# Feed-forward halves in two phases: all gate and up products first, hidden rows kept in device memory, then the down product accumulated over all 22 row blocks in eight PSUM banks per token chunk

## The chip, the cores and the metric

The kernel runs on 1 core of one Trainium2 chip. The metric is the device time of one execution in microseconds (us), lower is better. A core has five engines that run beside each other and meet by semaphores: TensorE (PE; its weight loads are listed apart as PEld), VectorE (DVE), ScalarE (ACT), GpSimd (POOL), and SyncE (SP), which here only issues DMA transfers. PSUM, where TensorE accumulates, has eight banks.

## The reference

One layer of a hybrid decoder on 1024 prompt tokens and 8 sample tokens (T = 1032 in all) of width D = 1024, all in float32. Two of its parts are the feed-forward halves that the change is about; F = 2816.

```python
def swiglu(h, wg, wu, wd):
    return (jax.nn.silu(h @ wg) * (h @ wu)) @ wd

def ffn_half(x, g, wg, wu, wd):
    return x + 0.5 * swiglu(rms_norm(x, g), wg, wu, wd)

def block(x, l, mix_fn):
    x = ffn_half(x, g_ffn1[l], w1_gate[l], w1_up[l], w1_down[l])
    u = rms_norm(x, g_mix[l])
    ...   # attention, pooling and memory branches, merged into x
    x = ffn_half(x, g_ffn2[l], w2_gate[l], w2_up[l], w2_down[l])
    return x, states
```

`rms_norm` multiplies a row by the reciprocal root of its mean square and by a gain. The outputs are the normed x and the new cache rows.

## The kernel before

Everything is kept transposed: x is a tile of 128 partitions by KD = 8 blocks by 1032 tokens. The tokens are cut into three chunks of 352, 352 and 328 (`CHUNKS`). Every float32 product is made from three matmuls of rounded parts (`product`, L434 to L439): high weights by high rows, low weights by high rows, high weights by low rows. So each weight tile and each activation tile has to be split: ACT copies it to the rounded high part, DVE subtracts that from the raw tile for the low part.

The stages follow each other: `load_tokens`, `ffn` ("ffn1"), `front` (input projection, attention, memory keys), `blend` (gates, branch outputs, merge), `ffn` ("ffn2") and `final`. Each stage has one block of instructions per engine, and all engines meet between the stages.

In `ffn` the hidden width is 22 blocks of 128 (FT), taken in 11 pairs (PAIRS). One pair is:

- six units (GU_UNITS: block t of the pair, chunk c) of 48 matmuls: 24 for the gate, 24 for the up product, into two of banks 0 to 3 in turn. DVE scales both by the row norms (L608, L610), ACT takes Silu (L553), DVE multiplies (L612), rounds (L613) and subtracts (L614) to get the two parts of the hidden rows;
- 24 down units (DOWN_UNITS: chunk c, output block o) of six matmuls (two row blocks by three), into banks 4 to 7 in turn. DVE adds half of each result to x (L627). A bank is used again four units later, on the semaphore `down_added`.

SP loads the weights ahead, one buffer each for gate (`stream.raw`), up (`raw_up`) and down (`raw_d`, 1 MB for the two row blocks). The gate and up weights of block t are replaced as soon as its three units are done (L119, L123; L543, L582), the down weights after unit 1 (L558, L620). The first ten pairs run in a hardware loop (`Fori`) on PE and ACT.

In ffn1 the last pair also prepares the norm of the next stage. As each piece of x is final, ACT squares it (L402) and makes its gained high part (L139), DVE makes the low part (L145), and POOL adds the squares (L407) for the first two chunks, DVE for the third. A matmul with the constant mean (L415, `tensor_mean`) sums them over the partitions, ACT takes the root (L420) and DVE the reciprocal (L425). For chunk 0 the root and reciprocal are made within the last pair. What is left over is handed to the next stage as a `Rest`: the parts of chunk 2 and the roots from chunk 1 on. There `rest.scalar` and `rest.vector` run ahead of that stage's own work, and PE waits for the roots before its first unit of chunk 2 (`Rest.tensor`). `front` gives its PE three banks (L813 is the wait for one of them), and DVE takes each result at L870, scaled by the norm.

## Time and profile before

| | |
|---|---|
| Median of 3 runs | 2605.3 us (2605.16 to 2605.95) |
| The profiled execution | 2608.53 us, of which the span from first to last instruction is 2606.8 us |
| PE busy | 2523.9 us, 97% of the span |
| DVE, ACT, POOL busy | 1239.1 us (48%), 557.6 us (21%), 129.0 us (5%) |
| Mean granted clock of TensorE | 0.982 of full speed |
| DMA | 172.66 MB, 66 GB/s over the span |

The profiled execution took 3.2 us more than the median of the runs. Its time, not the span alone, is what a change of the sum is set against. Matmuls overlap in the profile (one of 352 columns is shown as some 320 ns, and the next starts 160 ns later), so the pace is read from the starts of matmuls and from the length of a stretch with a known count, not from the busy time. A granted clock of 1.00 is the upper of TensorE's two levels (2.4 GHz), 0.50 the lower (1.2 GHz).

### The profile page before, as it was taken

What the parts mean: (1) busy time and instruction counts of PE and PEld (TensorE: products, weight loads), DVE (VectorE), ACT (ScalarE), POOL (GpSimd) and SP (SyncE); (2) the same over time, 40 slices, a digit from 0 to 9 for tenths busy, and PEclk for the clock granted to TensorE, in tenths of its full rate; (3) what the DMA queues carried; (4) which work ended last, traced back from release to release, by engine and by line L of the source; (5) the groups of instructions that cost most, each with busy time, mean ns of one, the idle gap of its engine ahead of it and who ended that gap; (6) DMA issues with size and microseconds to landing.
All of it is one profiled execution on the core that took longest, in us unless ns stands there. A gap on an engine that the chain in (4) does not pass through costs nothing. (4 is left out here: it accounts for less than half of the span.)

```text
span 2606.8 us, 39024 instructions
## 1 busy us (share of the span) xinstructions
PE 2523.9 (97%) x15959; PEld 2476.7 (95%) x15959; DVE 1239.1 (48%) x2248; ACT 557.6 (21%) x1056; POOL 129.0 (5%) x192
## 2 busy tenths in 40 slices
PE   7999999999998999999899799999899999999998
PEld 6999999999997899999899799989899999999997
DVE  6444444444454363444455534342644444444444
ACT  5111111111123232333322212132311111111112
POOL 0000000000011110001201100002000000000000
PEclk8999999999999998999999989999999999999999
DMA  4111111111002532112432612101211111111101
GB/s 165 34 47 48 48 48 48 48 48 48 32 1 83 189 122 83 46 60 70 119 126 88 170 57 106 41 33 49 81 49 48 48 48 48 48 48 48 48 0 74
DMA packets 108498, 172.66 MB, mean 66 GB/s; under 512 B 4822, under 2 KB 90070, under 8 KB 108025
## 3 DMA queue, kind: packets, MB, share of 16 engines
q1 hardware_dynamic: 95384, 119.33, 14.0%
q0 software_dynamic: 13024, 52.07, 6.1%
q8 instruction: 64, 1.05, 0.2%
q14 instruction: 26, 0.21, 0.0%
HBM read 149.79 MB, written 21.59 MB: 66 GB/s over the span
## 5 line engine op out<-in xcount | busy, mean ns | idle before, releaser
L437 PE MATMUL ps<-uh,stream_high 128*128 128x352 f32 (+1 forms) x2448 | 804.0, 328 | 23.6 <-DVEq L2034 9.1
L438 PE MATMUL ps<-uh,stream_low 128*128 128x352 f32 (+1 forms) x2448 | 791.5, 323 | 0.0
L439 PE MATMUL ps<-ul,stream_high 128*128 128x352 f32 (+1 forms) x2448 | 787.5, 322 | 0.0
L437 PEld LDWEIGHTS ps<-uh,stream_high 128*128 128x128 f32 x2448 | 467.3, 191 | 33.1 <-issue 24.5
L438 PEld LDWEIGHTS ps<-uh,stream_low 128*128 128x128 f32 x2448 | 467.0, 191 | 1.7 <-issue 1.0
L439 PEld LDWEIGHTS ps<-ul,stream_high 128*128 128x128 f32 x2448 | 467.5, 191 | 0.0
L437 PE MATMUL ps<-uh,ffn_up_h 128*128 128x352 f32 (+1 forms) x1056 | 338.8, 321 | 5.3 <-DVE ffn_up_l L582 5.3
L437 PE MATMUL ps<-ffn_hid_h,ffn_d_h 128*128 128x352 f32 (+1 forms) x1056 | 339.6, 322 | 3.3 <-DVE x L627 3.3
L438 PE MATMUL ps<-ffn_hid_h,ffn_d_l 128*128 128x352 f32 (+1 forms) x1056 | 340.1, 322 | 0.0
L439 PE MATMUL ps<-ffn_hid_l,ffn_d_h 128*128 128x352 f32 (+1 forms) x1056 | 338.4, 320 | 0.0
L438 PE MATMUL ps<-uh,ffn_up_l 128*128 128x352 f32 (+1 forms) x1056 | 338.0, 320 | 0.0
L608 DVE TENSOR_TENSOR ffn_silu<-ps,rstd 128x352 f32<-128x352 f32 x132 | 68.1, 516 | 567.5 <-PE ps L439 567.5
L439 PE MATMUL ps<-ul,ffn_up_h 128*128 128x352 f32 (+1 forms) x1056 | 336.3, 318 | 0.0
L553 ACT ACTIVATE ffn_silu<-ffn_silu 128x352 f32<-128x352 f32 x132 | 64.9, 492 | 1224.3 <-DVE ffn_silu L608 1224.3
L437 PEld LDWEIGHTS ps<-ffn_hid_h,ffn_d_h 128*128 128x128 f32 x1056 | 198.5, 188 | 6.7 <-DVE x L627 6.0
L437 PEld LDWEIGHTS ps<-uh,ffn_up_h 128*128 128x128 f32 x1056 | 198.6, 188 | 5.9 <-DVE ffn_up_l L582 5.9
L439 PEld LDWEIGHTS ps<-ffn_hid_l,ffn_d_h 128*128 128x128 f32 x1056 | 199.3, 189 | 0.0
L438 PEld LDWEIGHTS ps<-uh,ffn_up_l 128*128 128x128 f32 x1056 | 198.8, 188 | 0.0
L438 PEld LDWEIGHTS ps<-ffn_hid_h,ffn_d_l 128*128 128x128 f32 x1056 | 198.6, 188 | 0.2
L439 PEld LDWEIGHTS ps<-ul,ffn_up_h 128*128 128x128 f32 x1056 | 198.7, 188 | 0.0
L627 DVE SCALAR_TENSOR_TENSOR outer<-ps,outer 128x352 f32<-128x352 f32 (+1 forms) x264 | 131.3, 514 | 76.5 <-PE ps L439 75.8
L627 DVE SCALAR_TENSOR_TENSOR x<-ps,x 128x352 f32<-128x352 f32 (+1 forms) x264 | 131.2, 513 | 67.8 <-PE ps L439 67.2
(277 smaller groups left out, 2446.7 us busy)
## 6 DMA issues: line engine op xcount, KB each, us to landing
stream_raw<-in_w_in SPq DMA_DIRECT2D x25, 1024.0 KB, 5.3
stream_raw<-in_w_gate SPq DMA_DIRECT2D x22, 1024.0 KB, 5.2
ffn_raw_up<-in_w_up SPq DMA_DIRECT2D x22, 1024.0 KB, 7.2
ffn_raw_d<-in_w_down SPq DMA_DIRECT2D x22, 1024.0 KB, 4.8
front_beside<-in_cache_mem_kv POOLq DMA_DIRECT2D x16, 512.0 KB, 4.8
outer<-in_cache_win_kv POOLq DMA_DIRECT2D x6, 1024.0 KB
x_kept<-x POOLq DMA_DIRECT2D x1, 4128.0 KB, 19.1
outer<-x_kept POOLq DMA_DIRECT2D x1, 4128.0 KB, 12.5
```

What stands on the lines that cost most here:

```text
L437: pe.matmul(out, w_high, a_high, start=first, stop=False)
L438: pe.matmul(out, w_low, a_high, start=False, stop=False)
L439: return pe.matmul(out, w_high, a_low, start=False, stop=last)
L553: act.activation(silu[:, n % 2, width(c)], silu[:, n % 2, width(c)], ACT.Silu).then_inc(silu_done, 1)
L608: dve.tensor_tensor(gate, m.ps[:, 2 * (n % 2), width(c)], by, ALU.mult).then_inc(gate_scaled, 1)
L627: dve.scalar_tensor_tensor(m.x[:, o, chunk(c)], m.ps[:, 4 + n % 4, width(c)], 0.5, m.x[:, o, chunk(c)], ALU.mult, ALU.add).then_inc(down_a ...
```

## The change

`ffn` is cut in two phases. The first makes all 66 gate and up units without a down unit between them; DVE writes the hidden rows unrounded into a ring of four tiles (`hid`), and POOL stores each (176 KB) into a tensor in device memory. The second has 66 steps (DOWN_STEPS: chunk c by row block f). For each, SP loads one block of down weights (512 KB) and the hidden rows of that block and chunk (176 KB) into a ring of three; ACT rounds the rows, then the weights; DVE subtracts the rows, then the weights; and PE makes 24 matmuls, three for each of the eight output blocks o, each into bank o. Over the 22 blocks of a chunk the banks accumulate, and only then DVE adds them to x: 24 adds per half and not 264. The split parts have two buffers, so ACT may start step s when PE has finished step s-2. Steps 0 and 1 are split within the last pair. In return the down weights are loaded and split three times, once per chunk, and the hidden rows make a way out and back.

In ffn1 the norm work of chunk c is spread over the steps 2 to 9 of the next chunk; all three means are taken at the end, in banks 3, 5 and 6, and all three roots and reciprocals are left to the next stage. All loops of `ffn` are written out; PE executes as many matmuls as before.

```diff
--- before
+++ after
+HID_RING = 4
+DOWN_RING = 3
+DOWN_STEPS = NCH * FT
+ADDS = NCH * KD
...
+class Down:
...
+    def wait_step(self, engine, s):
+        c, f = divmod(s, FT)
+        if f == FT - 1:
+            engine.wait_ge(self.done, (c + 1) * KD)
+        else:
+            engine.wait_ge(self.step_done, s + 1 - c)
+    def load(self, sp, s):
+        c, f = divmod(s, FT)
+        if s >= DOWN_RING:
+            sp.wait_ge(self.ready, s - DOWN_RING + 1)
+        sp.dma_start(self.raw_d[:, s % DOWN_RING, :], self.w[:, f, :]).then_inc(self.arrived[s % DOWN_RING], 16)
+        n = f // 2 * GU_UNITS + f % 2 * NCH + c
+        sp.wait_ge(self.hid_stored[n % HID_RING], 16 * (n // HID_RING + 1))
+        sp.dma_start(self.raw_h[:, s % DOWN_RING, width(c)], self.hid[:, f, chunk(c)]
+                     ).then_inc(self.arrived[s % DOWN_RING], 16)
+    def scalar(self, act, s):
+        c = s // FT
+        act.wait_ge(self.arrived[s % DOWN_RING], 32 * (s // DOWN_RING + 1))
+        if s >= 2:
+            self.wait_step(act, s - 2)
+        act.activation(self.h_h[s % 2][:, width(c)], self.raw_h[:, s % DOWN_RING, width(c)], ACT.Copy).then_inc(self.rounded, 1)
+        act.activation(self.d_h[s % 2][:, :], self.raw_d[:, s % DOWN_RING, :], ACT.Copy).then_inc(self.rounded, 1)
+    def vector(self, dve, s):
+        c = s // FT
+        dve.wait_ge(self.rounded, 2 * s + 1)
+        dve.tensor_tensor(self.h_l[s % 2][:, width(c)], self.raw_h[:, s % DOWN_RING, width(c)],
+                          self.h_h[s % 2][:, width(c)].bitcast(F32), ALU.subtract)
+        dve.wait_ge(self.rounded, 2 * s + 2)
+        dve.tensor_tensor(self.d_l[s % 2][:, :], self.raw_d[:, s % DOWN_RING, :], self.d_h[s % 2][:, :].bitcast(F32),
+                          ALU.subtract).then_inc(self.ready, 1)
+    def tensor(self, pe, s, hid_done):
+        c, f = divmod(s, FT)
+        pe.wait_ge(self.ready, s + 1)
+        for o in range(KD):
+            if f == 0 and c == 0 and o == 0:
+                pe.wait_ge(hid_done, PAIRS * GU_UNITS)
+            if f == 0 and c:
+                pe.wait_ge(self.added, (c - 1) * KD + o + 1)
+            last = product(pe, self.m.ps[:, o, width(c)], self.d_h[s % 2][:, o * P:(o + 1) * P],
+                           self.d_l[s % 2][:, o * P:(o + 1) * P], self.h_h[s % 2][:, width(c)],
+                           self.h_l[s % 2][:, width(c)], f == 0, f == FT - 1)
+            if f == FT - 1:
+                last.then_inc(self.done, 1)
+        if f < FT - 1:
+            last.then_inc(self.step_done, 1)
+    def add(self, dve, n):
+        c, o = divmod(n, KD)
+        dve.wait_ge(self.done, n + 1)
+        dve.scalar_tensor_tensor(self.m.x[:, o, chunk(c)], self.m.ps[:, o, width(c)], 0.5, self.m.x[:, o, chunk(c)],
+                                 ALU.mult, ALU.add).then_inc(self.added, 1)
...
-        norm = Norm(st, m, next_norm, (0, 3, 6)) if next_norm is not None else None
+        norm = Norm(st, m, next_norm, (3, 5, 6)) if next_norm is not None else None
...
         @block.sync
...
             load_up(0)
-            load_d(0)
-            with sp.Fori(1, PAIRS) as i:
-                stream.load(sp, base + i, wg, lambda i: i * (2 * P), i)
-                sp.wait_ge(up_split, i * 2)
+            for i in range(1, PAIRS):
+                stream.load(sp, base + i, wg, i * 2 * P)
                 load_up(i)
-                sp.wait_ge(d_split, i)
-                load_d(i)
             if then is not None:
                 stream.load(sp, base + PAIRS, *then)
+            for s in range(DOWN_STEPS):
+                down.load(sp, s)
...
         @block.tensor
...
-                    rest.tensor(pe, c)
-                    pe.wait_ge(hid_done, i * GU_UNITS + (n + 1))
+                    if i == 0:
+                        rest.tensor(pe, c)
+                    if i * GU_UNITS + n >= 2:
+                        pe.wait_ge(hid_done, i * GU_UNITS + n - 1)
...
-                pe.wait_ge(d_split, i + 1)
-                for n in range(DOWN_UNITS):
-                    c, o = divmod(n, KD)
-                    if o == 0:
-                        pe.wait_ge(hid_done, i * GU_UNITS + (NCH + c + 3))
-                    pe.wait_ge(down_added, i * DOWN_UNITS + (n + 1))
-                    for t in range(2):
-                        last = product(pe, m.ps[:, 4 + n % 4, width(c)], d_h[:, t, o * P:(o + 1) * P],
-                                       d_l[:, t, o * P:(o + 1) * P], hid_h[:, t, chunk(c)], hid_l[:, t, chunk(c)],
-                                       t == 0, t == 1)
-                    last.then_inc(down_done, 1)
-                    if last_pair and norm and c and o == 5:
-                        norm.tensor_mean(pe, c - 1, c * KD)
-            with pe.Fori(0, LAST) as i:
-                pair(i, False)
-            pair(LAST, True)
+            for i in range(PAIRS):
+                pair(i)
+            for s in range(DOWN_STEPS):
+                down.tensor(pe, s, hid_done)
             if norm:
-                norm.tensor_mean(pe, NCH - 1, DOWN_UNITS)
+                for c in range(NCH):
+                    pe.wait_ge(down.added, LATE + norm.banks[c] + 1)
+                    norm.tensor_mean(pe, c, (c + 1) * KD)
...
         @block.scalar
...
+                    if not more and n in (1, 3):
+                        down.scalar(act, n // 2)
...
+            def normed(n):
+                c, o = divmod(n, KD)
+                act.wait_ge(down.added, n + 1)
+                norm.scalar_square(act, n, n % 2, m.x[:, o, chunk(c)], c)
+                if n < LATE:
+                    norm.parts.scalar_high(act, o, c)
+            for s in range(DOWN_STEPS):
+                c, f = divmod(s, FT)
+                if s >= 2:
+                    down.scalar(act, s)
+                if norm and c and 2 <= f < 2 + KD:
+                    normed((c - 1) * KD + f - 2)
...
-                    if c == 1 and o == 6:
-                        norm.scalar_root(act, 0)
+            if norm:
+                for n in range(LATE, ADDS):
+                    normed(n)
...
         @block.vector
...
-                    order.then_wait(dve.tensor_copy(hid_h[:, t, chunk(c)], hid))
-                    dve.tensor_tensor(hid_l[:, t, chunk(c)], hid, hid_h[:, t, chunk(c)].bitcast(F32),
-                                      ALU.subtract).then_inc(hid_done, 1)
+                    if u >= HID_RING:
+                        dve.wait_ge(hid_stored[slot], 16 * (u // HID_RING))
+                    order.then_wait(dve.tensor_tensor(out, m.ps[:, 2 * (n % 2) + 1, width(c)], by, ALU.mult))
+                    dve.wait_ge(silu_done, u + 1)
+                    dve.tensor_tensor(out, gate, out, ALU.mult).then_inc(hid_done, 1)
+                    if not more and n in (1, 3):
+                        down.vector(dve, n // 2)
...
-                for n in range(DOWN_UNITS):
-                    c, o = divmod(n, KD)
-                    dve.wait_ge(down_done, i * DOWN_UNITS + (n + 1))
-                    dve.scalar_tensor_tensor(m.x[:, o, chunk(c)], m.ps[:, 4 + n % 4, width(c)], 0.5, m.x[:, o, chunk(c)],
-                                             ALU.mult, ALU.add).then_inc(down_added, 1)
-                    if n == KD - 1 and (more or not norm):
-                        low(i, 1, more)
-                    if not more and norm:
-                        if n == 0:
-                            low(i, 1, more)
-                        elif n <= LATE:
-                            next_low(n - 1)
-                        if n > LATE:
-                            norm.add(dve, n - 1, (n - 1) % 2, NCH - 1)
-                        if c == 1 and o == 7:
-                            norm.vector_invert(dve, 0)
...
+            for s in range(DOWN_STEPS):
+                c, f = divmod(s, FT)
+                if s >= 2:
+                    down.vector(dve, s)
+                if f == 0 and c:
+                    for o in range(KD):
+                        down.add(dve, (c - 1) * KD + o)
+                if norm and c and 2 <= f < 2 + KD:
+                    n = (c - 1) * KD + f - 2
+                    norm.parts.vector_low(dve, n + 1, f - 2, c - 1)
+            for o in range(KD):
+                down.add(dve, LATE + o)
+                if norm and o:
+                    norm.add(dve, LATE + o - 1, (LATE + o - 1) % 2, NCH - 1)
             if norm:
-                norm.add(dve, DOWN_UNITS - 1, (DOWN_UNITS - 1) % 2, NCH - 1)
-        if norm:
-            @block.gpsimd
-            def _(gp):
+                norm.add(dve, ADDS - 1, (ADDS - 1) % 2, NCH - 1)
+        @block.gpsimd
+        def _(gp):
+            for u in range(PAIRS * GU_UNITS):
+                i, n = divmod(u, GU_UNITS)
+                t, c = divmod(n, NCH)
+                gp.wait_ge(hid_done, u + 1)
+                gp.dma_start(hid_out[:, 2 * i + t, chunk(c)], hid[:, u % HID_RING, width(c)]
+                             ).then_inc(hid_stored[u % HID_RING], 16)
...
-    return Rest(norm.parts, NCH - 1, norm, 1) if norm else None
+    return Rest(norm.parts, NCH - 1, norm, 0) if norm else None
```


Three places of the order of instructions, before and after.

TensorE of ffn1, where the pair's last gate and up unit ends and the first down matmuls stand, before (`hid_h`, `hid_l` and `d_h`, `d_l` are the high and low parts of hidden rows and down weights):

```order
L439 MATMUL ps<-ul,ffn1_up_h1 128x328
L523 ISA [waits ffn1_hid_done,ffn1_d_split]
L437 MATMUL ps<-ffn1_hid_h,ffn1_d_h 128x352 [waits ffn1_down_added]
L438 MATMUL ps<-ffn1_hid_h,ffn1_d_l 128x352
L439 MATMUL ps<-ffn1_hid_l,ffn1_d_h 128x352
```

and now, at the one such place of ffn1 (step 0), and at step 1 and the start of chunk 1:

```order
L442 MATMUL ps<-ul,ffn1_up_h1 128x328
L440 MATMUL ps<-ffn1_h_h0,ffn1_d_h0 128x352 [waits ffn1_hid_done,ffn1_down_ready]
L441 MATMUL ps<-ffn1_h_h0,ffn1_d_l0 128x352
...
L440 MATMUL ps<-ffn1_h_h1,ffn1_d_h1 128x352 [waits ffn1_down_ready]
...
L440 MATMUL ps<-ffn1_h_h0,ffn1_d_h0 128x352 [waits ffn1_down_added,ffn1_down_ready]
```

The first down matmul now uses a bank of the gate products and waits for the hidden rows of the very last unit; before, the down units had banks of their own and began with chunk 0, whose rows had long been made.

VectorE of ffn1, in the down units of the last pair before:

```order
L627 SCALAR_TENSOR_TENSOR x<-ps,x 128x352 [waits ffn1_down_done]
L145 SCALAR_TENSOR_TENSOR ul<-x,gain,uh 128x352 [waits ffn1_part_high]
L627 SCALAR_TENSOR_TENSOR x<-ps,x 128x352 [waits ffn1_down_done]
```

and now, where chunk 0 ends and chunk 1 begins:

```order
L496 TENSOR_TENSOR ffn_h_l<-ffn_raw_h,ffn_h_h 128x352 [waits ffn1_down_rounded]
L499 TENSOR_TENSOR ffn_d_l<-ffn_raw_d,ffn_d_h 128x1024 [waits ffn1_down_rounded]
L521 SCALAR_TENSOR_TENSOR x<-ps,x 128x352 [waits ffn1_down_done] x8
L496 TENSOR_TENSOR ffn_h_l<-ffn_raw_h,ffn_h_h 128x352 [waits ffn1_down_rounded]
L499 TENSOR_TENSOR ffn_d_l<-ffn_raw_d,ffn_d_h 128x1024 [waits ffn1_down_rounded]
L496 TENSOR_TENSOR ffn_h_l<-ffn_raw_h,ffn_h_h 128x352 [waits ffn1_down_rounded]
```

The low parts of the norm no longer alternate with single adds; eight adds in a row stand between the split of one step and that of the next.

ScalarE at the start of `front`, before:

```order
L139 ACTIVATE uh<-x,gain 128x328 x8
L420 ACTIVATE rstd<-ps,eps 128x352 [waits ffn1_meaned]
L420 ACTIVATE rstd<-ps,eps 128x328 [waits ffn1_meaned]
```

and now:

```order
L139 ACTIVATE uh<-x,gain 128x328 x8
L420 ACT_TABLE_LOAD
L420 ACTIVATE rstd<-ps,eps 128x352 [waits ffn1_meaned] x2
L420 ACTIVATE rstd<-ps,eps 128x328 [waits ffn1_meaned]
```

The load of the root's table and one more root moved here from the last pair of ffn1.

## Rows read from the trace of the kernel before

**Rows 1.** The page's first part: busy time and share of the span.
```profile
PE 2523.9 (97%) x15959; PEld 2476.7 (95%) x15959; DVE 1239.1 (48%) x2248; ACT 557.6 (21%) x1056; POOL 129.0 (5%) x192
```

**Rows 2.** Windows: stretch: length, busy per engine (count), PEclk, DMA share, GB/s.
```profile
153.44:176.24 22.80, 22.80 (x146) 22.80 (x145) 15.75 (x30) 3.66 (x4) 0.00 (x0) 1.00 0.29 92
176.24:221.50 45.26, 45.26 (x291) 45.26 (x289) 16.70 (x29) 6.18 (x8) 0.00 (x0) 1.00 0.06 23
765.98:796.10 30.12, 26.77 (x150) 23.09 (x148) 28.67 (x50) 21.38 (x42) 15.48 (x16) 1.00 0.00 1
```

**Rows 3.** Timeline of PE, end of a pair's gate units: start, duration, instruction.
```profile
289.41 0.31 PE L439 MATMUL ps<-ul,ffn_up_h 128*128 128x328 f32 x1
289.56 0.33 PE L437 MATMUL ps<-ffn_hid_h,ffn_d_h 128*128 128x352 f32 x1
```

**Rows 4.** Timeline of DVE at the same place: scale, then multiply.
```profile
289.76 0.50 DVE L608 TENSOR_TENSOR ffn_silu<-ps,rstd 128x328 f32<-128x328 f32 x1 [4.58 <-PE ps L439]
...
290.87 0.50 DVE L612 TENSOR_TENSOR ffn_up<-ffn_silu,ffn_up 128x328 f32<-128x328 f32 x1 [0.21 <-ACT ffn_silu L553]
```

**Rows 5.** Timeline, first up weights of ffn1: ACT to DVE to PE.
```profile
41.31 1.06 ACT L543 ACTIVATE ffn_up_h<-ffn_raw_up 128x1024 fp32r<-128x1024 f32 x1 [6.42 <-DMA ffn_raw_up<-in_w_up]
...
42.40 1.23 DVE L582 TENSOR_TENSOR ffn_up_l<-ffn_raw_up,ffn_up_h 128x1024 fp32r<-128x1024 f32 x1 [7.66 <-ACT ffn_up_h L543]
...
43.68 0.43 PE L437 MATMUL ps<-uh,ffn_up_h 128*128 128x352 f32 x1 [2.37 <-DVE ffn_up_l L582]
```

**Rows 6.** Timeline in blend: PE's last matmul, ACT released by it.
```profile
1344.65 0.31 PE L439 MATMUL ps<-blend_late_l,blend_o_h 128*128 128x328 f32 x1
...
1345.06 0.63 ACT L1928 ACTIVATE blend_o_h<-blend_raw_o 128x512 fp32r<-128x512 f32 x1 [3.65 <-PE ps L439]
```

**Rows 7.** Groups by form: ACT's unscaled copy of 352 columns.
```profile
L1933 ACT ACTIVATE uh<-blend_mix 128x352 fp32r<-128x352 f32 x16 | 6.5, 482 | 0.0
```

**Rows 8.** Page part 6, loads: each 1 MB; a window with a fuller queue.
```profile
ffn_raw_d<-in_w_down SPq DMA_DIRECT2D x22, 1024.0 KB, 4.8
...
40.90:43.80 2.90, 0.53 (x4) 0.24 (x3) 1.40 (x2) 2.49 (x5) 0.00 (x0) 1.00 1.04 380
```

**Rows 9.** Timeline of DVE: four adds out of PSUM in a row.
```profile
300.21 1.81 DVE L627 SCALAR_TENSOR_TENSOR x<-ps,x 128x352 f32<-128x352 f32 x4
```

**Rows 10.** Timeline, last pair of ffn1: POOL's add, DVE beside it, DVE alone.
```profile
773.67 0.95 POOL L407 TENSOR_TENSOR ffn_ssum<-ffn_ssum,ffn_sq 128x352 f32<-128x352 f32 x1 [0.24 <-ACT ffn_sq L402]
...
774.18 0.83 DVE L145 SCALAR_TENSOR_TENSOR ul<-x,gain,uh 128x352 fp32r<-128x352 f32 x1
...
791.64 0.57 DVE L145 SCALAR_TENSOR_TENSOR ul<-x,gain,uh 128x352 fp32r<-128x352 f32 x1
```

**Rows 11.** Timeline, end of ffn1 and start of front.
```profile
795.93 0.31 PE L439 MATMUL ps<-ffn_hid_l,ffn_d_h 128*128 128x328 f32 x1
...
798.62 0.82 PE L415 MATMUL ps<-ffn_ssum,mean 128*128 128x328 f32 x2 [2.37 <-DVE ffn_ssum L407]
800.74 0.63 PE L437 MATMUL ps<-uh,stream_high 128*128 128x352 f32 x1 [1.30 <-DVEq L813]
...
797.03 0.49 DVE L627 SCALAR_TENSOR_TENSOR x<-ps,x 128x328 f32<-128x328 f32 x1
```

**Rows 12.** Timeline, roots, reciprocals and the third take in front.
```profile
787.14 1.28 ACT L420 ACT_TABLE_LOAD   x1
...
804.26 0.95 ACT L420 ACTIVATE rstd<-ps,eps 128x352 f32<-128x352 f32 x2
...
804.94 4.59 DVE L425 RECIPROCAL rstd<-rstd 128x352 f32<-128x352 f32 x2
...
813.67 0.50 DVE L870 TENSOR_TENSOR outer<-ps,rstd 128x328 f32<-128x328 f32 x1 [1.67 <-PE ps L439]
```

**Rows 13.** Windows with idle PE ahead, or a lower clock.
```profile
788.20:791.80 3.60, 0.34 (x4) 0.07 (x2) 2.78 (x3) 1.68 (x5) 0.93 (x1) 1.00 0.00 0
...
800.20:803.60 3.40, 2.86 (x10) 2.89 (x11) 2.43 (x6) 3.03 (x7) 1.80 (x2) 0.50 0.52 154
```

102 lines of the change are left out of this document (40 added, 62 removed).

## Prediction

> **What bounds the kernel now.** I read the busy shares first: PE is busy for 97% of the span [rows 1], so only time on PE counts. Then the windows by stage. A pair's 288 gate and up matmuls fill 45.26 us and its 144 down matmuls 22.80 us, PE busy in all of both at full clock [rows 2]; the other 19 ordinary pairs read alike. That is 0.1571 us and 0.1584 us per matmul. There is no stall to take out of these pairs. The one exception is the last pair of ffn1: its down units take 30.12 us and PE is busy for 26.77 of them, since DVE is busy for 28.67 with adds and the norm's low parts in turn [rows 2]. So the change can win in that pair, in the pace of the down matmuls, and nowhere else in the halves; what it adds decides the sign.
>
> **Gate and up phase: 0.** It issues the same matmuls. DVE loses the rounding and subtraction per unit, but waits for PE there anyway. POOL's 132 stores run where POOL had nothing to do in the halves, and each ring tile comes up again four units (about 30 us) later. The weight loads now have 45 us per pair where they had 68, and they are issued when the split frees the buffer; the next one is needed three units (23 us) later, and 1 MB lands in 4.8 us [rows 8]. The branches of the loops cost nothing that shows: the stretches on either side leave no gap [rows 2].
>
> **Last pair of ffn1: -7.3 us.** The alternation of adds and low parts goes. 30.12 - 22.80 = 7.3 [rows 2].
>
> **Passage to phase two: +1.9 in each half, +3.9.** The first down matmul waits for the hidden rows of the last unit. Before, it followed the last gate matmul after 0.15 us, at 289.56 [rows 3], while the multiply of that unit ended at 290.87 + 0.50 = 291.37 [rows 4]. PE would now start at about 291.42, with the 0.05 between DVE's end and PE's start of [rows 5]. That is 1.86 late; the first matmul after a wait is 0.1 longer (0.43 against 0.33 [rows 5, 3]).
>
> **Does the split keep up with PE?** One step is 24 matmuls: 3.87 us for 352 columns, 3.63 for 328 (a mean step of 24 x 0.1584 = 3.80, shared out by the widths). Step s may be split once step s-2 is done. Counted from the first matmul of step s-1: ACT starts 0.41 after the previous matmul's start [rows 6], that is 0.26 after this point. Then the rows' copy 0.48 [rows 7], the weights' copy 1.06, 0.03 to DVE, the subtraction 1.23, 0.05 to PE [rows 5]; the subtraction of the rows lies beside the weights' copy. Sum 3.11. The weight load of step s goes ahead of its matmul by one matmul, so it is due at 3.71 or 3.48. The slack is 0.6 and 0.37 us: no stall in an ordinary step, but a thin cover for 132 of them.
>
> The loads have a ring of three. The slot of step s comes free with the split of step s-3, some 8.8 us before ACT needs it (8.3 in the narrow chunk); 1 MB lands in 4.8, and 688 KB per 3.6 us is 196 GB/s, where a filled queue moved 380 [rows 8]. Taken as 0.
>
> **Beside the norm (ffn1, 16 steps): 0, at worst +1.** POOL adds squares again. The row shows DVE's low part at 0.83 us while POOL's add ran, 0.57 alone [rows 10]: 0.26 more, under the slack of 0.37, so I take 0. Were DVE slowed in proportion to the overlap (0.26 in 0.44 shared; here up to 0.76 shared), the subtraction would be 0.45 longer and each of eight narrow steps late by about 0.1. The Trainium skill, "SBUF — State Buffer", section "SBUF: two separate sides", has it that VectorE with two inputs from SBUF and GpSimd share one port pair, that the first to start holds it for its whole instruction, and that the other waits. By that rule the sum would hold 0 here, and POOL would be late instead of DVE.
>
> **Chunk ends: +1.5 in each half, +3.0.** At the first step of chunks 1 and 2 DVE makes eight adds between two splits. From the first matmul of the old chunk's last step: that step's successor is split at 3.06, the adds take 8 x 0.45 [rows 9] to 6.7, then the rows' subtraction 0.5 and the weights' 1.23 to 8.4. PE has finished two steps at 7.74, and at 7.50 where the second is narrow. Stalls of 0.7 and 0.9 with 0.1 each for the restart: 1.8. Neighbouring DVE rows overlap by about 0.1 (four adds of 0.53 in 1.81), at three joints of each, hence 1.5. The banks themselves are free in time: the adds keep 0.45 each and PE needs 0.48 (0.45) per bank.
>
> **End of ffn1 and start of front: +1.9 and +0.2.** The last eight adds alternate with the norm's adds on DVE at the old pitch of 0.82 us while PE makes an output block in 0.45. The first add may start 0.7 after the last step's start, the last one 7 x 0.82 later, at 6.45, and the mean follows an add by 798.62 - 797.03 = 1.59 [rows 11]: at 8.04. PE's last matmul starts at 3.47, so the gap is 4.57, where it was 798.62 - 795.93 = 2.69. The other two means fall into it. In front ACT loads the root's table (1.28) after 804.26, and DVE makes three reciprocals of 2.3 in place of two [rows 12]: the first take could start at about 813.0 and free its bank at 813.5. PE wants that bank when its third unit is done, at about 813.3 (the third take waited for PE until 813.67 [rows 12]). So 0.2.
>
> **Pace of the down matmuls: 0, within 4.1 either way.** Now every three matmuls change the bank where six did, and a step has one semaphore where every six matmuls had two. The nearest row is the old down phase, 0.1584. If the gate phase's 0.1571 held, 3168 matmuls would give back 4.1; if the extra 0.0013 came from the change of bank it would double, +4.1.
>
> **End of ffn2: 0.** Eight adds follow PE at 0.45 each, as before.
>
> **Sum:** -7.3 + 3.9 + 3.0 + 1.9 + 0.2 = +1.7 us. The profiled execution took 2608.5 and would become 2610.2; its time stands 3.2 above the median of the runs, so on the median 2605.3 becomes 2607.0. A measurement of this kernel tells about 0.2%, 5.2 us, from no change.
>
> **Rivals.**
> *The split falls behind (slower, 2620).* Everything on the chain from PE's end of step s-2 to the ready weights was measured in quiet places; now SP, ACT, DVE and the queue meet in each step. It decides from 0.4 to 0.6 us more than worked out: a row of loads landing late, or ACT and DVE slower beside them. A step that is late by 0.1 stalls PE every second time, and 0.1 more goes for the restart: 66 x 0.2 = 13 us. For it: the thin slack. Against it: it takes a miss of a sixth of the chain, and the loads have twice their time. 0.16.
>
> *The clock falls (slower, 2616).* A stretch of 3.4 us at clock 0.50 came after the idle end of ffn1 [rows 13]; its ten matmuls filled 2.86 us, 0.29 each where 0.16 is the rule, so it cost about 1.4 us. The change adds six waits (two passages, four chunk ends) and lengthens that idle end: six such stretches are 8.5 us, 2616. Against it: 3.57 us of idle PE around 790 left the clock at 1.00 [rows 13], and the new waits are under 2 us. The Trainium skill, "TensorE: Matmul & The Clock Gate", section "A second HAM failure mode: psum-queue depth-cycling", speaks against the change: it tells of a kernel that cycled its PSUM banks each iteration, idled briefly between groups, and whose clock went up and down for it. The old down units cycled four banks at 1.00 [rows 2], so the trace does not bear it out so far. 0.06.
>
> *The pace is slower (2611).* The bank change is what costs; a little over the bound of no change. 0.08.
>
> *The pace is the gate phase's, and the start of each half gains (faster, 2600).* The first up weights no longer share the queue with a down load, and PE stands until they are split; ACT waited 6.42 us for them [rows 5]. With 4.1 from the pace and up to 1 at each start, less the sum, 2601; 2600 with chunk ends hidden in part. 0.12.
>
> *As worked out*, 2603 to 2610 around 2607.0: 0.58.
>
> **Numbers.** The likeliest is the forecast, 2607.0. The range 2600 to 2619 takes in the pace both ways, one more fall of the clock, and the first half of the late split; some 0.15 is left out. Faster by over 0.2%: 0.12. Slower by over 0.2%: 0.16 + 0.06 + 0.06 of the slow pace = 0.28. Within 0.2%: 0.60.
>
> **What would show it.** Right: phase two of 66 steps in about 251 us plus some 1.5; a PE gap of 1.9 before step 0; PE waits for DVE's weights only at the second steps of chunks 1 and 2; the last mean 4.6 after the last down matmul; the last pair's 7 us gone. Wrong: PE waits for DVE in ordinary steps, ACT waits for DMA in phase two, a clock below 1.00 there, or a matmul pace outside 0.157 to 0.160.

## The result, and the profile after

The changed kernel took 2598.3 us in the median of 11 runs (2595.4 to 2601.6), the kernel before 2605.2 beside it on the same chip (11 runs, 2602.3 to 2607.9). The ratio is 0.9975, with a 95% interval of 0.9965 to 0.9984: faster by 6.9 us. The forecast was 2607.0 with a range of 2600 to 2619. It named the wrong sign, and the time lies 1.7 us below the range.

Both profiled executions can be set against each other, 2608.5 before and 2599.4 after. PE makes the same 15,959 matmuls in the same order of stages, so the start of the n-th matmul of one trace can be subtracted from that of the other. This table is worked out in that way, up to the last matmul; the last column is after minus before. Four of the six mean matmuls stood within ffn1 before and stand behind it now. So the second row counts the 4752 matmuls from its first on, before with these four among them; from the first to the last of ffn1's own matmuls it is 760.25 and 752.26, a difference of -8.0, and the third row's is then +1.8.

| stretch | before | after | difference |
|---|---|---|---|
| to the first matmul of ffn1 | 35.69 | 35.15 | -0.5 |
| ffn1, 4752 matmuls | 759.80 | 752.41 | -7.4 |
| means, front, blend | 1035.46 | 1036.68 | +1.2 |
| ffn2, 4752 matmuls | 754.81 | 753.42 | -1.4 |
| final | 13.91 | 12.87 | -1.0 |

First the busy shares of the changed kernel's page, with three windows of ffn1 (a gate pair, wide steps and narrow steps of phase two; wide is 352 columns, narrow 328), then the waits inside phase two (waiting engine, tile and line, what it waited for: us in total, times, longest).

```profile
PE 2517.6 (97%) x15959; PEld 2470.4 (95%) x15959; DVE 1079.0 (42%) x1746; ACT 682.8 (26%) x1280; POOL 210.7 (8%) x324
...
175.14:220.40 45.26, 45.26 (x291) 45.26 (x290) 13.46 (x22) 6.76 (x10) 3.25 (x6) 1.00 0.21 71
546.86:615.62 68.76, 68.76 (x434) 68.76 (x434) 31.52 (x36) 26.06 (x36) 0.00 (x0) 1.00 0.55 185
722.86:780.32 57.46, 57.46 (x386) 57.46 (x385) 34.05 (x38) 27.19 (x42) 8.12 (x6) 1.00 0.53 182
```

```profile
ACT ffn_h_h L490 <- PE ps L442: 136.6, 64, 4.0
DVE ffn_h_l L496 <- ACT ffn_h_h L490: 78.8, 62, 3.3
...
PE ps L440 <- DVE ffn_hid L670: 1.8, 1, 1.8
...
PE ps L440 <- DVE ffn_d_l L499: 0.7, 2, 0.4
```

Read the windows first. A gate pair takes 45.26 us as before [rows 2]. The second window is 18 wide steps of chunk 0, 432 matmuls: 0.1592 us each. The third is 16 narrow ones, 384 matmuls: 0.1496. In the kernel before, by the starts of matmuls in the same way, a wide down matmul took 0.1616 and a narrow one 0.1519; their mean is the 0.1584 of the prediction. **The down matmuls run faster than both bounds that the prediction had drawn.** PE is busy in all of each window and the clock is 1.00, so this isn't a stall that went away. Then the waits: PE waits for the split at two of 66 steps only, ACT never for a transfer. The split keeps up.

The passage to phase two, as timelines of PE and DVE (start, duration, instruction, and in brackets the idle time before it with its releaser):

```profile
537.02 0.31 PE L442 MATMUL ps<-ul,ffn_up_h 128*128 128x328 f32 x1
539.13 0.40 PE L440 MATMUL ps<-ffn_h_h,ffn_d_h 128*128 128x352 f32 x1 [1.80 <-DVE ffn_hid L670]
```

```profile
538.48 0.50 DVE L670 TENSOR_TENSOR ffn_hid<-ffn_silu,ffn_hid 128x328 f32<-128x328 f32 x1 [0.21 <-ACT ffn_silu L618]
```

From start to start 2.11 us, where 0.15 stood [rows 3]: the 1.96 of the prediction. The end of chunk 0, on DVE and PE:

```profile
621.20 1.22 DVE L499 TENSOR_TENSOR ffn_d_l<-ffn_raw_d,ffn_d_h 128x1024 fp32r<-128x1024 f32 x1 [0.43 <-ACT ffn_d_h L491]
622.34 3.53 DVE L521 SCALAR_TENSOR_TENSOR x<-ps,x 128x352 f32<-128x352 f32 x8
625.79 0.51 DVE L496 TENSOR_TENSOR ffn_h_l<-ffn_raw_h,ffn_h_h 128x352 fp32r<-128x352 f32 x1
626.22 1.22 DVE L499 TENSOR_TENSOR ffn_d_l<-ffn_raw_d,ffn_d_h 128x1024 fp32r<-128x1024 f32 x1
...
626.94 0.32 PE L442 MATMUL ps<-ffn_h_l,ffn_d_h 128*128 128x352 f32 x1
627.49 0.43 PE L440 MATMUL ps<-ffn_h_h,ffn_d_h 128*128 128x352 f32 x1 [0.23 <-DVE ffn_d_l L499]
```

Eight adds in a row, then the split of step 23, and PE stands from 627.10, where the next matmul was due, to 627.49. At the end of chunk 1 it is 0.59. With 0.1 for each restart a half loses 1.2 here.

The end of ffn1, PE and DVE, then the clock there:

```profile
787.41 0.31 PE L442 MATMUL ps<-ffn_h_l,ffn_d_h 128*128 128x328 f32 x1
...
791.80 1.43 PE L415 MATMUL ps<-ffn_ssum,mean 128*128 128x328 f32 x2 [1.91 <-DVE ffn_ssum L407]
794.57 0.63 PE L440 MATMUL ps<-uh,stream_high 128*128 128x352 f32 x1 [1.34 <-DVEq L869]
...
800.09 6.98 DVE L425 RECIPROCAL rstd<-rstd 128x352 f32<-128x352 f32 x3 [1.23 <-ACT rstd L420]
```

```profile
791.10:794.50 3.40, 1.43 (x2) 0.50 (x2) 0.50 (x1) 0.12 (x2) 0.00 (x0) 0.50 0.00 0
794.50:798.00 3.50, 3.43 (x12) 3.46 (x13) 3.00 (x7) 3.50 (x8) 1.66 (x2) 0.52 0.74 224
```

The last mean comes 4.39 after the last down matmul (2.69 before [rows 11]). The clock is at its lower level from 791.1 to 798, twice as long as before [rows 13], but half of that lies on the idle stretch. From the last down matmul to front's first it is 7.16, where 4.81 stood [rows 11]; 0.6 of the 2.35 are the four mean matmuls that moved here, so the end costs 1.75 more than before. Front then loses another 0.75, by the starts of its first 97 matmuls: 0.2 while the clock is lower, 0.28 at the bank that waits for the third reciprocal, and 0.28 at a later matmul (L1441) that waits for DVE.

### The profile page after: what moved, and what is told of

It is laid out like the page before. It is cut to its first block and busy times, and to the rows that moved or that the text cites. A ratio compares the mean times of both kernels' runs of the same rounds, so it can differ in the third digit from the quotient of the medians.

```text
span 2597.6 us, 37078 instructions
## 1 busy us (share of the span) xinstructions
PE 2517.6 (97%) x15959; PEld 2470.4 (95%) x15959; DVE 1079.0 (42%) x1746; ACT 682.8 (26%) x1280; POOL 210.7 (8%) x324
## 5 line engine op out<-in xcount | busy, mean ns | idle before, releaser
L440 PE MATMUL ps<-ffn_h_h,ffn_d_h 128*128 128x352 f32 (+1 forms) x1056 | 336.9, 319 | 4.9 <-DVE ffn_hid L670 3.6
L442 PE MATMUL ps<-ffn_h_l,ffn_d_h 128*128 128x352 f32 (+1 forms) x1056 | 336.3, 318 | 0.0
L441 PE MATMUL ps<-ffn_h_h,ffn_d_l 128*128 128x352 f32 (+1 forms) x1056 | 336.1, 318 | 0.0
L440 PEld LDWEIGHTS ps<-ffn_h_h,ffn_d_h 128*128 128x128 f32 x1056 | 198.5, 188 | 6.5 <-issue 4.1
L442 PEld LDWEIGHTS ps<-ffn_h_l,ffn_d_h 128*128 128x128 f32 x1056 | 198.5, 188 | 0.0
L441 PEld LDWEIGHTS ps<-ffn_h_h,ffn_d_l 128*128 128x128 f32 x1056 | 198.4, 188 | 0.0
L499 DVE TENSOR_TENSOR ffn_d_l<-ffn_raw_d,ffn_d_h 128x1024 fp32r<-128x1024 f32 x132 | 161.7, 1225 | 54.9 <-ACT ffn_d_h L491 54.9
L704 POOL DMA_DIRECT2D ffn_hid_out<-ffn_hid x132 | 71.6, 543 | 976.2 <-DVE ffn_hid L670 976.2
```

The lines of the kernel that those rows point to most:

```text
L440: pe.matmul(out, w_high, a_high, start=first, stop=False)
L441: pe.matmul(out, w_low, a_high, start=False, stop=False)
L442: return pe.matmul(out, w_high, a_low, start=False, stop=last)
L499: dve.tensor_tensor(self.d_l[s % 2][:, :], self.raw_d[:, s % DOWN_RING, :], self.d_h[s % 2][:, :].bitcast(F32), ALU.subtract).then_inc(sel ...
L704: gp.dma_start(hid_out[:, 2 * i + t, chunk(c)], hid[:, u % HID_RING, width(c)]).then_inc(hid_stored[u % HID_RING], 16)
```

## The experiments

Theory and rivals stood on the pace of the down matmuls first, since it is the term that failed: from the loop that is no longer there (L), from fewer waits and signals (S), from the order in which banks are changed (B, later O), or from where the rows lie in SBUF (A). C and R, in later expectations, stand for chance: a rhythm that PE falls into whatever the place.

### The loop, the waits, the banks

**p1_loops_written_out**, the kernel before:

```diff
-            with pe.Fori(0, LAST) as i:
-                pair(i, False)
+            for i in range(LAST):
+                pair(i, False)
```

> The kernel before, with PE's hardware loop over the ten pairs of each half written out, nothing else. The down matmuls of the kernel before start 0.1616 us apart (352 columns) and 0.1519 (328), those of the changed kernel 0.1592 and 0.1498; over 3168 matmuls of both halves that is some 7 us. Theory L (the loop: waits against register values, two semaphore instructions for every six matmuls): the down pace falls to 0.159 and 0.150 and the time by 7, to about 2598. Theory B (three matmuls to a bank in place of six): the down pace stays at 0.1616 and 0.1519, the time within 1 of the kernel before. Theory S (a wait and a signal for every six matmuls, in whatever form): as B.

Measured: 2607.7 against 2607.4 of the kernel before (1.0004, 0.9995 to 1.0014), wide 0.1616, narrow 0.1519. L is out.

**p2_before_six_fewer_waits**, the kernel before:

```diff
-                    pe.wait_ge(down_added, i * DOWN_UNITS + (n + 1))
+                    if o % 2 == 0:
+                        pe.wait_ge(down_added, i * DOWN_UNITS + (n + 2))
...
-                    last.then_inc(down_done, 1)
+                    if o % 2:
+                        last.then_inc(down_done, 2)
```

> The kernel before, loops kept; in the down units PE waits for a free bank and signals once for two units (12 matmuls) in place of once for six matmuls; order of matmuls and banks as before. Theory S: half of the semaphore work goes, the down pace at 352 columns falls by half of the difference or more, to 0.1604 or below, and the time by 3 to 4. Theory L: much the same, since half of the register waits go. Theory B: 0.1616 stays, time unchanged. In the last pair of ffn1, where DVE bounds, the coarser signals may add up to 0.5.

**p3_before_three**, the same and:

```diff
+                        for t in range(2):
+                            for b in range(2):
+                                last = product(pe, m.ps[:, 4 + (n + b) % 4, width(c)],
+                                               d_h[:, t, (o + b) * P:(o + b + 1) * P],
```

> The kernel before, loops kept, waits and signals once for 12 matmuls as in the run before this one, and within the 12 the bank changes after every three matmuls (row block 0 of two output blocks, then row block 1 of both) and not after six. Theory B: the down pace falls to 0.1592 at 352 columns and 0.1498 at 328, the time by about 7 to 2598, and the run with fewer waits alone shows none of it. Theories L and S: the pace is that of the run with fewer waits, whatever it is; the order adds nothing.

Measured: 2618.7 (1.0046, 1.0032 to 1.0060) and 2617.3 (1.0037, 1.0023 to 1.0052). Both are slower because PE stops once in each pair: after eight adds DVE makes a weight split, and the coarser signal no longer covers it. From one unit's last matmul to the next unit's first it is 0.62 us there. I had named the risk for the last pair only. Left and right of that stop the pace can be read: with fewer waits it is the old one to the third digit (0.1611 to 0.1622 in each group of 12 wide matmuls, 0.1519 narrow), so S is out. With three matmuls to a bank the narrow ones fall to 0.1500 and the wide ones stay (0.1610 to 0.1619).

**p4_after_bank_each**, the changed kernel, two output blocks in turn:

```diff
+            for j, (w, r) in enumerate(((h, rows), (l, rows), (h, rest))):
+                for b in range(2):
+                    last = pe.matmul(self.m.ps[:, o + b, width(c)], w[:, (o + b) * P:(o + b + 1) * P], r,
+                                     start=f == 0 and j == 0, stop=f == FT - 1 and j == 2)
```

> The changed kernel, with the matmuls of phase two in another order: two output blocks in turn, so that the bank changes after every matmul and not after three; weights are loaded as often. Theory B, read as the fewer matmuls in a row into a bank the faster: the pace of phase two falls below 0.1592 at 352 columns, to 0.157 or so, and the time by 3 to 7. Theories L and S: the pace stays at 0.1592, time within 1 of the changed kernel. At chunk ends PE asks for two banks at once, which may add 0.3 at each of four places.

Measured: 2602.2 (0.9981, 0.9970 to 0.9992), wide 0.1593, narrow 0.1498: the pace of the changed kernel. B as a rule is out; for the narrow matmuls of the kernel before, p3 shows that the order has a part. One thing in the trace of the changed kernel was left unexplained by all three: its steps alternate, 3.84 and 3.80 us, all through chunks 0 and 1, though the same code issues them. Even and odd steps differ in their buffers only.

### The place of the rows

The rows' tiles are 1408 bytes long, 5.5 times 256. So the second tile of each part begins 128 bytes off the first, counted within 256; the weight tiles, 4096 long, all begin alike. Places below are given in bytes within 256 from the weights' place, high part and low part: even steps stand at 0, 0 and odd ones at 128, 128.

**a1_rows_all_as_odd** and **a2_rows_all_as_even**, the changed kernel (the first line in a1 alone):

```diff
+        self.gap = st.sbuf("gap", [P, 96])
-        self.h_h = [st.sbuf(f"h_h{n}", [P, CH], F32R) for n in range(2)]
-        self.h_l = [st.sbuf(f"h_l{n}", [P, CH], F32R) for n in range(2)]
+        self.h_h = [st.sbuf(f"h_h{n}", [P, 384], F32R) for n in range(2)]
+        self.gap2 = st.sbuf("gap2", [P, 64])
+        self.h_l = [st.sbuf(f"h_l{n}", [P, 384], F32R) for n in range(2)]
```

> The changed kernel; only the places in SBUF of the four tiles of rounded hidden rows move, so that all lie at the offset (within 256 bytes) that those of the odd steps had. In the changed kernel the even steps of chunks 0 and 1 take 3.84 us and the odd ones 3.80; the two sets of buffers are written by the same code and differ in where they lie (0 and 128 bytes within 256 for the rows; the weights alike). Theory A (where the rows lie sets the pace): even and odd steps both take 3.80, phase two is 0.9 shorter per half, the time 1.8 less than the changed kernel. Theory O (the order of banks and signals, not the place): 3.84 and 3.80 stay, time unchanged within 1.

> As the run before this one, but all four tiles lie as those of the even steps did. Theory A: all steps of chunks 0 and 1 take 3.84, phase two is 0.9 longer per half, the time 1.8 more than the changed kernel. Theory O: 3.84 and 3.80 stay.

Measured: a1 2603.6 (0.9986, 0.9973 to 0.9999), a2 2600.1 (0.9973, 0.9962 to 0.9984). The alternation is gone in both, as only A has it. In a2 every wide step takes 3.87 in ffn1 and 3.84 in ffn2, where A had 3.84 in both. In a1 they take 3.80, but not in chunk 0 of ffn1. Windows of 18 steps each of a1, chunk 0 and chunk 1 of ffn1:

```profile
547.14:619.14 72.00, 72.00 (x434) 72.00 (x433) 31.53 (x36) 26.09 (x36) 0.00 (x0) 1.00 0.53 177
642.68:711.08 68.40, 68.40 (x434) 68.40 (x433) 38.63 (x45) 30.38 (x46) 8.00 (x5) 1.00 0.55 186
```

The same tiles, the same order, PE busy throughout at full clock: 4.00 us a step, then 3.80. The change falls on the chunk end, where PE waited. So place moves the pace, and each of these two places had two: 3.80 and 4.00 at 128, 128, and 3.84 and 3.87 at 0, 0. The wait at the chunk end didn't change the 3.87 of a2.

**a3_before_rows_aligned** and **a4_before_rows_aligned_three**, the kernel before and p3:

```diff
+        gap = st.sbuf("gap", [P, 40])
...
+        gap2 = st.sbuf("gap2", [P, 96])
-        hid_h = st.sbuf("hid_h", [P, 2, T], F32R)
-        hid_l = st.sbuf("hid_l", [P, 2, T], F32R)
+        hid_h = st.sbuf("hid_h", [P, 2, NCH * 384], F32R)
+        gap3 = st.sbuf("gap3", [P, 64])
+        hid_l = st.sbuf("hid_l", [P, 2, NCH * 384], F32R)
```

> The kernel before; only the hidden rows move: each piece of 352 or 328 columns of the high and the low part begins at 128 bytes within 256, as the rows of the odd steps do in the changed kernel, where before its pieces began at several offsets (0, 32, 64, 128 and others). Order, banks, waits and signals stay. Theory A: the down matmuls of 352 columns fall from 0.1616 us to 0.159 or below, those of 328 from 0.1519 to 0.150, and the time by up to 7, to about 2600. Theory O: both stay and so does the time, within 1.

> The kernel before with both: rows moved as in the run before this one, and the order of the run with three matmuls to a bank (which took the 328-column matmuls to 0.1500 and left those of 352 at 0.1615, and stalls 0.57 once per pair for its coarser signals, 11 in all). Theory A with O for the narrow chunk: 352 falls to 0.159, 328 stays at 0.150, the down phase of a pair is 22.8 + 0.57 - 0.33 = 23.0 us. Theory A alone: 352 as in the run before this one. If neither place nor order nor both bring 0.159 at 352 columns, the cause is in what else the phases differ by (accumulation over 66 matmuls in place of six).

Measured: 2618.1 (1.0041, 1.0025 to 1.0057) and 2623.7 (1.0063, 1.0039 to 1.0087). The pace moved, which O doesn't allow, but to the other side of what A had: 96 wide matmuls of a3 in 16.00, 0.1667 each in every pair. (The first gap moves the weights as well, by 160 bytes.) In a4 they begin at 0.1667 too. After the one stop in each pair they go on at 0.158 in 16 of 20 pairs and at 0.1667 in the other four. Two pairs of ffn1, each with 60 wide matmuls ahead of the stop and the last 18 behind it:

```profile
291.09:301.09 10.00, 10.00 (x62) 10.00 (x61) 6.82 (x14) 3.66 (x4) 0.00 (x0) 1.00 0.00 0
304.49:307.34 2.85, 2.85 (x20) 2.85 (x19) 0.96 (x2) 0.00 (x0) 0.00 (x0) 1.00 1.09 367
428.66:438.66 10.00, 10.00 (x63) 10.00 (x62) 6.82 (x14) 3.66 (x4) 0.00 (x0) 1.00 0.00 0
442.09:445.09 3.00, 3.00 (x19) 3.00 (x19) 0.96 (x2) 0.00 (x0) 0.00 (x0) 1.00 1.04 355
```

Place 128, 128 again, and again two paces. They are those of a1: 24 matmuls at 0.1667 are 4.00 and at 0.1583 they are 3.80. A stop of PE stood between them, but not every stop changed the pace.

**s1_places**, the changed kernel, each pair of steps at another place:

```diff
+    def rows(self, tile, s):
+        first = PLACES[self.half][s // 2][0 if tile is self.h_h else 1] // 4
+        return tile[s % 2][:, first:first + CHUNKS[s // FT][1]]
```

> The changed kernel; the tiles of rounded hidden rows are 512 bytes longer, and each pair of steps begins its high and its low rows at another of eight offsets (0 to 448 bytes, in steps of 64) against the weight tiles: 44 combinations of two steps each over the wide chunks of both halves, 22 in the narrow ones. Same matmuls, same order, same banks. Theory A (where the rows lie sets the pace): steps differ with the offsets, between 3.80 us or less and 4.00 at 352 columns, and 384 with 128 and 0 with 256, which stood alone in earlier runs at 3.80 and 3.84 to 3.87, read alike here. Theory C (chance: the engine falls into one of several rhythms after a stall, whatever the place): steps keep the rhythm over changes of offset. The time is within 5 of the changed kernel either way.

Measured: 2608.65 us, one run. The step times follow the table of offsets at once, also where neighbours differ much, so C falls as the general rule. Two steps each, of ffn1, at 128, 128; at 128, 64; at 128, 256:

```profile
609.78:617.38 7.60, 7.60 (x50) 7.60 (x49) 3.50 (x4) 2.90 (x4) 0.00 (x0) 1.00 0.55 185
571.13:579.02 7.89, 7.89 (x50) 7.89 (x49) 3.50 (x4) 2.90 (x4) 0.00 (x0) 1.00 0.56 179
648.56:656.35 7.79, 7.79 (x50) 7.79 (x49) 5.93 (x7) 4.63 (x8) 3.20 (x2) 1.00 0.55 181
```

Of the 44 wide combinations (second step of each, two that followed a chunk end left out):

| wide step, us | combinations | examples: high, low (offsets within 512) |
|---|---|---|
| 3.80 | 3 | 128, 128; 384, 128; 384, 384 |
| 3.84 to 3.85 | 25 | 0, 0; 64, 64; 192, 192; 0, 256; 64, 320 |
| 3.86 to 3.89 | 13 | 256, 256; 192, 128; 128, 0; 128, 256 |
| 3.95 | 1 | 128, 64 |

A narrow step took 3.57 where high and low part stood 128 apart within 256, 3.63 or 3.64 where they stood alike, and 3.68 at the worst. In a2, at 0, 256, they stood alike too and took 3.57.

The offset within 256 bytes doesn't fix the step: 0, 0 took 3.84 and 256, 256 took 3.87, and 128, 64 took 3.95 where 128, 320 took 3.84. Either the offset within 512 counts, or more places than 128, 128 have several paces, as the 3.84 and 3.87 of a2 at 0, 256 would have it. The runs don't tell these apart.

**a5_before_other_place**, the kernel before, with places read from that table:

```diff
+        gap = st.sbuf("gap", [P, 16])
+        hid_h = st.sbuf("hid_h", [P, 2, NCH * 384], F32R)
+        hid_l = st.sbuf("hid_l", [P, 2, NCH * 384], F32R)
+        def part(c, late=0):
+            first = 384 * c + (late if c == NCH - 1 else 0)
+            return slice(first, first + CHUNKS[c][1])
```

> The kernel before; only the hidden rows move, to places that the table of steps read well for both widths: all pieces of 352 columns begin 64 bytes (within 256) after the place of the weights, in high and low part alike (0.1600 us per matmul in that table), and the pieces of 328 columns at 64 in the high and 192 in the low part (0.149). Order, banks, waits and signals stay those of the kernel before. Theory A (the place alone sets the pace, in any order of matmuls): 0.1616 becomes 0.1600 and 0.1519 becomes 0.149, a pair's down phase 22.5 in place of 22.8, the 22 pairs 6.6 less: 2599, 0.9975 against the kernel before. Theory AO (place and order together set it, so the table holds only for its own order): the pace moves, but to other values; the earlier placement of this kernel went to 0.1667 where the table has 0.1583.

Measured: 2599.25 (0.9977, 0.9966 to 0.9987). Its wide and narrow down units of one pair:

```profile
287.62:302.98 15.36, 15.36 (x99) 15.36 (x98) 11.73 (x22) 3.66 (x4) 0.00 (x0) 1.00 0.30 97
302.98:310.12 7.14, 7.14 (x49) 7.14 (x49) 4.02 (x8) 0.00 (x0) 0.00 (x0) 1.00 0.26 84
```

96 matmuls in 15.36 are 0.1600, 48 in 7.14 are 0.149, together 22.50 where 22.81 stood. **This run shows that the place alone is enough to move the pace by nearly as much as the change did**: the weights lie where they lay, and only the hidden rows moved. At equal places the old order and the new one also have equal paces. Wide at 64, 64: 0.1600 here and 3.84 a step in s1. Wide at 128, 128: 0.1667 and 0.1583 in a3 and a4, 4.00 and 3.80 a step in a1. Narrow at 128, 128: 0.1516 in a3, 3.64 a step in a1.

That the time is the changed kernel's too proves less, since its rows lie elsewhere. Of its 7.4 us, 5.1 are in wide matmuls, which a new order of banks left alone in p3; of the theories tried only the place remains there. What else runs beside PE was not tried, and the gate pairs of b2 and v4 below differ by something of that kind. The other 2.3 are in narrow ones, which that order took to 0.1500 with the rows where they were, so place and order both stand there. No run put the rows at their old places in the new order.

### The joints

A joint is a place where two phases or two chunks meet.

**t1_three_joints**, the changed kernel (edits 1 and 2; edit 3 issues the weights of steps 0 and 1 right after `load_up(0)`):

```diff
-        for o in range(KD):
-            if f == 0 and c == 0 and o == 0:
-                pe.wait_ge(hid_done, PAIRS * GU_UNITS)
+        for o in ((4, 5, 6, 7, 0, 1, 2, 3) if s == 0 else range(KD)):
+            if s == 0 and o in (0, 2):
+                pe.wait_ge(hid_done, PAIRS * GU_UNITS - 1 + o // 2)
...
+                if f == 0 and c:
+                    for o in range(2):
+                        down.add(dve, (c - 1) * KD + o)
                 if s >= 2:
                     down.vector(dve, s)
```

> The changed kernel with three joints altered, each read at its own place in the trace. (1) Step 0 takes its output blocks in the order 4 to 7, then 0 to 3, so that only banks 0 and up wait for the last unit's rows: theory (the 1.96 us before step 0 is the wait for banks 0 to 3, not for data) the gap goes to 0.15 and each half gains 1.9; rival (step 0 waits for its split weights or rows) it stays. (2) DVE makes two of the eight adds of a chunk end before the split of the first step and six after it: the stalls of 0.4 and 0.6 at the second steps of chunks 1 and 2 go, 1.2 less per half with restarts. (3) Weights of steps 0 and 1 are loaded at the very start of each half, as the down weights were in the kernel before: if these shared the queue with the first up weights and that was the gain of the start, the first pair of ffn2 gets 0.9 longer again, that of ffn1 0.2. Sum against the changed kernel: -3.8 - 2.4 + 1.1 = -5.1 us, 0.9955 against the kernel before.

Measured: 2593.5 (0.9945, 0.9932 to 0.9959). The passage:

```profile
536.76 0.31 PE L442 MATMUL ps<-ul,ffn_up_h 128*128 128x328 f32 x1
536.91 0.32 PE L440 MATMUL ps<-ffn_h_h,ffn_d_h 128*128 128x352 f32 x1
```

No wait in either half: it was for the banks of the last gate units and not for data, since step 0 now begins with banks 4 to 7. The signal that frees a bank comes with L670, though L668 was the last to read it. The last gate pair takes 45.26 and not 47.21. Phase two is 1.16 shorter in ffn1 and 1.09 in ffn2, with no wait of PE left in it. Edit 3 was to cost 0.9 in ffn2 and cost nothing (first pair 49.28, in the changed kernel 49.48). With the loads early or late, the first pair of a half took 49.0 to 50.4 us in the eleven traces that I had by then, that of ffn2 in p1 49.35 where the kernel before had 50.38. So the late loads don't explain the gain of the start. Over all 19 kernels the first pair of ffn2 took 50.2 to 50.4 in three of the nine with the old down phases, and at most 49.5 in the ten others; whether the old order makes the long one likelier stays open.

### What the lever gives

**v2_down_placed** (joints 1 and 2, wide rows at 128, 128, narrow ones at 0, 128) and **v1_placed** (also the normed rows chunk by chunk):

```diff
+def place(k, c):
+    first = CHUNKS[c][0] * KD + k * CHUNKS[c][1]
+    return slice(first, first + CHUNKS[c][1])
...
-        m.uh = sb("uh", [P, KD, T], F32R)
-        m.ul = sb("ul", [P, KD, T], F32R)
+        m.uh = sb("uh", [P, KD * T], F32R)
+        m.ul = sb("ul", [P, KD * T], F32R)
```

> The changed kernel with the two joints that gave (output blocks 4 to 7 first in step 0; two of the eight adds before the split at chunk ends; no early loads), and the hidden rows of phase two at the best places of the table: wide rows 128 bytes after the weights in both parts (3.80 per step), narrow ones at 0 and 128 (3.57). Theory A: 22 steps per half fall from 3.84 to 3.80 and the 20 or so narrow ones from 3.59 to 3.57, 1.3 per half, 2.6 in all beside the 6 of the joints: 2590, 0.9940 against the kernel before. Against it: one run with these places fell into a rhythm of 4.00 per step for chunk 0 of ffn1, which would cost 4.

> As the run before this one, and the normed rows that the gate and up, front and blend products read lie chunk by chunk (for each chunk its eight blocks of 352 or 328 columns one behind the other) and not block by block with a pitch of 1032 columns: wide blocks then begin at 0 and 128 bytes within 256 from the weights in turn, where before they began at eight offsets. Theory A: the gate phase's wide matmuls fall from 0.1607 to (0.1600 + 0.1583) / 2 = 0.1592, 2112 of them per half, 3.2 per half; 6.4 in all and a few more from front and blend: 2583, 0.9913. Theory AO: another value, either side.

Measured: v2 2608.5 (1.0008, 0.9998 to 1.0019), v1 2595.8 (0.9963, 0.9950 to 0.9976). In both all wide steps took 4.00. PE doesn't stop at passage or chunk end there, and none of the eight wide chunks went over to 3.80. It costs 44 x 0.18 x 2 = 16 us. The gate pair of v1 fell to 44.91 all the same:

```profile
173.98:218.88 44.90, 44.90 (x290) 44.90 (x289) 13.45 (x22) 6.74 (x10) 3.24 (x6) 1.00 0.21 71
```

**v3_placed_stable** and **b1_before_all_placed**: wide rows as in the changed kernel, narrow ones 128 apart, normed rows chunk by chunk with their narrow low part 128 bytes later (which moves every weight tile by 128 too); the second is the kernel before with a5's and these places.

> The changed kernel with the two joints; wide rows of phase two as in the changed kernel (even and odd steps at 0 and at 128 bytes within 256 from the weights, 3.84 and 3.80), so not at 128 in both, which fell to 4.00; narrow rows with high and low part 128 bytes apart (3.57 in every step seen so far); normed rows chunk by chunk as in the run before (45.25 to 44.91 per gate pair), their narrow low part moved by 128 bytes as well (0.1499 to 0.149). Theory A: joints -6.2, narrow steps -0.6 per half, gate pairs 11 x (0.34 + 0.10) = -4.8 per half, together -17 against the changed kernel: 2581, 0.991 against the kernel before; with front and blend a little lower. Theory R (rhythms that nothing but a try tells): wide steps at 4.00 again, or the gate phase above 45.25.

> The kernel before, with the places alone: hidden rows as in the run that gave 0.9977, normed rows as in the run beside this one. Its phases, loads, waits and loops stay. Theory A: 22 down phases of 22.50 and 22 gate phases of 44.81: -6.6 and -9.6: 2589, 0.994. What is left between this and the run beside it, some 8 us, is then what the change and its joints give apart from the pace: the last pair of ffn1 (-7.3), the chunk ends and the later means (+2 to +4), and half of the joints' gain. Theory R: as beside.

Measured: v3 2586.7 (0.9919, 0.9902 to 0.9936), b1 2594.15 (0.9947, 0.9931 to 0.9963). Phases two as forecast; the gate pairs 45.20 and 45.08, not 44.8. The table of the down steps did not carry to the gate phase.

**v4_placed_best** and **b2_before_best_places**: the same two without those 128 bytes.

> The run before, v3_placed_stable, without the 128 bytes by which it moved the narrow low part of the normed rows and, with them, every weight tile against the rows: its gate pairs took 45.20, those of the run with the same rows and unmoved weights (v1_placed) 44.91. Theory A: gate pairs 44.91 again, phase two as in v3 (3.84 and 3.80, narrow 3.58): 22 x 0.29 = 6.4 less than v3, 2580, 0.9895 against the kernel before. Theory R: another value of its own in either phase.

> The kernel before with the same change of places against b1_before_all_placed: gate pairs from 45.08 to 44.91, down phases 22.50 as there: 22 x 0.17 = 3.7 less than b1, 2590.5, 0.9935 against the kernel before. With v4 beside it at equal pace of the gate phase, the difference is what the two phases and their joints give without the gate pace: some 9 us.

Measured: v4 2584.2 (0.9914, 0.9901 to 0.9927), b2 2595.1 (0.9955, 0.9938 to 0.9973), the kernel before 2607.9 beside them. In v4 a gate pair and 18 wide steps:

```profile
174.34:219.24 44.90, 44.90 (x290) 44.90 (x289) 13.45 (x22) 6.75 (x10) 3.25 (x6) 1.00 0.21 71
541.26:610.02 68.76, 68.76 (x434) 68.76 (x433) 31.51 (x36) 26.05 (x36) 0.00 (x0) 1.00 0.58 185
```

v4 is the fastest of all, and beats the changed kernel. In b2 the gate pairs took 45.12 with rows and weights at the very places of v4, where they took 44.91: what else runs beside PE, or how the phase began, has a say too, and I can't name it. Between the traces of b2 and v4 ffn1 is 9.5 shorter and ffn2 2.5, counted by the n-th matmul; less 2.3 each for the gate pace, the two phases are worth 7.2 in ffn1, where the last pair was, and 0.2 in ffn2, where nothing was to be had.

## Why the prediction was wrong, point by point

**Pace of the down matmuls: the step that failed.** The prediction took "0, within 4.1 either way" for this term, from the old down phase, with the gate phase's pace as the better bound. Phase two took 247.2 us without its stalls, the old 11 down phases 11 x 22.81 = 250.9: -3.7 in each half, **-7.4 in all**, nearly twice the bound. Both bounds were rows of other tiles at other places, and neither bounds a third place: wide down matmuls ran at anything from 0.1583 to 0.1667 in these runs. The rival with the pace (2600, with 0.12) had the sign and nearly the time, but its bound was wrong in the same way, and its other part, a gain at the start of the halves, was 1.1 in the profiled pair and no steady gain of the change (t1). That it came so near the time is in part luck.

The Trainium skill, "TensorE: Matmul & The Clock Gate", section "Back-to-back issue gap", has a matmul taken by itself follow the last after about N / 2.4 + 2.5 ns when the array is warm; an estimate from that for 352 columns is 149. No run here shows that: the traces, with a weight load for each matmul, give 158 to 167, by where its operands lie and which of two paces it is in.

**Last pair of ffn1: -7.3, measured -6.7**, by the starts of matmuls (29.5 where the others have 22.8). The whole 7.3 are gone from there, but 0.6 of them are the four mean matmuls, which moved to the end; the prediction let all means but the last fall into PE's wait. In five of the nine kernels with the old down phases the clock also fell in this pair, for 3.4 or 6.8 us; in the kernel before it didn't.

**Passage: +3.9, measured +3.9.** The wait is the one named, on the signal of the last unit's rows; t1 shows that PE needed it for the banks and not for these rows.

**Chunk ends: +3.0, measured +2.4.** The mechanism and the two places are those forecast. Eight adds took 3.53 and the rows' split began beside the last of them.

**The split keeps up: yes.** It was done 2.96 after the step's first matmul, 3.11 forecast. In an ordinary step of the first chunk:

```profile
543.32 0.50 ACT L490 ACTIVATE ffn_h_h<-ffn_raw_h 128x352 fp32r<-128x352 f32 x1 [3.99 <-PE ps L442]
...
544.79 1.23 DVE L499 TENSOR_TENSOR ffn_d_l<-ffn_raw_d,ffn_d_h 128x1024 fp32r<-128x1024 f32 x1 [0.42 <-ACT ffn_d_h L491]
```

The rival of a late split had 0.16, and no step was late but the two at chunk ends. The clock stayed at 1.00 in both halves of this execution:

```profile
40.00:787.00 747.00, 743.02 (x4734) 741.79 (x4734) 298.45 (x428) 193.28 (x294) 62.43 (x83) 1.00 0.32 108
1826.00:2577.00 751.00, 746.58 (x4748) 745.09 (x4746) 282.47 (x414) 177.03 (x259) 35.75 (x66) 1.00 0.32 107
```

So the rival of a falling clock didn't come true here. It isn't out for every execution: p4 and s1 have the same wait of 1.8 us at the passage of ffn1, and behind it the clock was at its lower level for 3.4 us, and step 0 took 5.47 and not 3.93. From p4:

```profile
539.90:543.30 3.40, 3.40 (x14) 3.40 (x13) 0.90 (x1) 0.00 (x0) 1.10 (x2) 0.50 0.15 54
```

The other eight passages with that wait, in five traces, show no fall. (The 3.57 us of idle PE that the prediction holds against this rival are from start to start; PE stood idle for 3.26 of them.) Eight banks are cycled every 3.8 us here, with six waits of 0.4 to 2 us. The Trainium skill, "TensorE: Matmul & The Clock Gate", section "A second HAM failure mode: psum-queue depth-cycling", tells of a kernel whose clock went up and down for such cycling; the two windows of the changed kernel above, at 1.00, show nothing of the kind.

**Beside the norm: 0, measured 0 for PE**, but the size on DVE was wrong:

```profile
717.34 1.23 DVE L499 TENSOR_TENSOR ffn_d_l<-ffn_raw_d,ffn_d_h 128x1024 fp32r<-128x1024 f32 x1 [0.45 <-ACT ffn_d_h L491]
718.49 1.27 DVE L145 SCALAR_TENSOR_TENSOR ul<-x,gain,uh 128x352 fp32r<-128x352 f32 x1
...
717.77 1.60 POOL L407 TENSOR_TENSOR ffn_ssum<-ffn_ssum,ffn_sq 128x352 f32<-128x352 f32 x1 [2.61 <-ACT ffn_sq L402]
```

L145 took 1.27 (0.83 and 0.57 in [rows 10]), POOL 1.60 (0.95 there), L499 its usual 1.23. The order is the one of the rule that the prediction cited (the Trainium skill, "SBUF — State Buffer", section "SBUF: two separate sides"): POOL began while L499 ran and was long, then L145 began while POOL ran and was long. By that rule POOL stood until 718.57 and DVE until POOL had ended, and the trace agrees within 0.2. Both are late, not POOL alone. DVE is idle for some 0.25 us per step there.

**End of ffn1 and front: +1.9 and +0.2, measured +1.75 and +0.75.** The mechanism held; the last reciprocal ended at 807.07, and PE waited 0.28 for its bank, near the forecast. The rest of the 0.75 is the lower clock's second stretch (0.2), which the prediction left out, and one more wait for DVE (0.28).

**The sum.** -6.7 + 3.9 + 2.4 - 7.4 + 1.75 + 0.75 = -5.3. The measured -6.9 lies 1.6 beyond it, inside its interval (-4.2 to -9.1). The profiled pair differs by 9.1. Its remaining 3.8 are 1.1 in the first pairs, 0.5 ahead of ffn1, 1.3 in front and blend and 1.0 in final, where the code did not change. The stretch from the last down matmul of ffn1 to ffn2 took 1030 to 1041 over the 19 kernels traced, so the 1.3 is well within what that stretch varies by. Final took 12.87 to 12.94 in seven traces of kernels with the new phase two and 13.2 or 13.3 in three others; after the old down phases it took 13.8 to 14.1 in five and 13.0, 13.3, 13.3 and 15.1 in four. In this pair the 1.0 goes with the clock:

```profile
2592.30:2595.50 3.20, 2.84 (x14) 2.84 (x15) 3.13 (x7) 1.81 (x4) 0.00 (x0) 0.50 0.60 238
```

```profile
2577.66:2590.53 12.87, 8.82 (x71) 7.48 (x72) 8.11 (x19) 10.51 (x24) 0.00 (x0) 1.00 0.53 204
```

Before, it was at its lower level for 3.4 us of final; in the changed kernel it stayed up to final's last matmul. Six of the ten kernels with the new phase two read like that, all at 12.87 or 12.88, and none of the nine with the old one. Whether the change makes that fall rarer I leave open.

## What to carry to other kernels

Where one engine is busy for 97% of the span, an edit that gives its operands new tiles can also change its pace, by a few per cent in either direction, and this can outweigh the waits that the edit was made for: bound the pace from more than the two nearest rows, or look at where the operands begin. When two buffers used by the same code take different times in turn, compare their addresses before anything else; one kernel that puts every pair of steps at another offset gives a whole table at the price of one run, but each entry needs a second look: the 3.80 of 128, 128 did not come back in v2. An undone edit is no control if it moves the tiles too: hold the places fixed, and compare what is left.

## What the runs showed of the hardware that was not expected

- A matmul of 352 columns at full clock, weights loaded for each, started 0.1583 to 0.1667 us after the last, and one of 328 columns 0.147 to 0.153, in the means of whole steps. Moving the rows against the weights, with the same matmuls, order and waits, moved it (a1, a2, a5, s1). Within one chunk at one place, neighbouring wide steps agree to 0.01 us in 3.8 (a1, a2).
- At the offset 128, 128 the same stream ran at 3.80 or at 4.00 us a step, in the new order and in the old, and within a phase it changed over only at a stop of PE (a1, a4); four of the 20 stops in a4 and the one in a2 changed nothing. At 0, 0 it ran at 3.84 or at 3.87 (a2). Why it starts in the one or the other was not tried.
- That the cause is a meeting of PE's two reads, rows and weights, in the memory is my reading and not shown; no run changed the offset with the weights moved and everything else held.
- With the rows at their old places, three matmuls to a bank in place of six took the narrow ones from 0.1519 to 0.1500 us and left the wide ones alone (p3).
- Neither a written-out loop, nor half as many semaphore waits and signals, nor a change of the bank after every matmul moved the pace of wide matmuls by more than 0.0005 us.
